# Splitting an output projection by token columns, reloading in smaller pieces, and moving four waits in a decoder-and-experts kernel

**Profile.** The page is one execution under the profiler, slowest core; times in us unless marked ns, Lnnn a source line. Parts: engine busy times, 40 slices in busy tenths (PEclk is TensorE's granted clock), DMA queues, the critical chain, the costliest instruction groups (busy, mean ns, idle before and its releaser), DMA issues.

```text
span 1375.2 us, 16670 instructions
## 1 busy us (share of the span) xinstructions
PE 1326.7 (96%) x6823; PEld 734.4 (53%) x6823; DVE 420.7 (31%) x1092; ACT 259.8 (19%) x586; POOL 37.1 (3%) x57
## 2 busy tenths in 40 slices
PE   9999997999999999999999999999999999999997
PEld 8888886888887444443443444433344343433343
DVE  3755465787312322121212121111212111212112
ACT  2113373375201210110110101101011010101102
POOL 0000012210000000000000000000000000000000
PEclk9999999999999999999999999999999999999999
DMA  9444446899898899999999999999999999999995
GB/s 250 153 137 144 152 163 209 267 324 312 245 299 328 324 411 415 429 433 430 428 433 429 431 432 430 429 434 430 427 433 431 428 430 435 428 431 432 430 421 190
DMA packets 93876, 488.93 MB, mean 356 GB/s; under 512 B 8505, under 2 KB 73529, under 8 KB 78297
## 3 DMA queue, kind: packets, MB, share of 16 engines
q1 hardware_dynamic: 84384, 460.46, 82.6%
q0 software_dynamic: 4608, 24.41, 5.1%
q10 hardware_dynamic: 4809, 2.98, 0.8%
HBM read 476.91 MB, written 11.19 MB: 355 GB/s over the span
## 4 chain that ended last, share of the span: by engine, by line
PE 71%; DMA 24%; DVE 2%; ACT 1%; issue 1%; ACTq 0%; POOLq 0%; POOL 0%; SPq 0%; DVEq 0%
PE bank L314 69%; DMA ring<-in_w_gate_up 9%; DMA plain_conv<-in_w_gate_up 9%; DMA ring<-in_w_down 3%; DMA plain_conv<-in_w_down 3%; PE bank L938 2%; DMA out<-plain_conv 1%; DVE ring L1633 0%; DVE plain_conv L1623 0%; ACT ring L697 0%; ACTq L665 0%; ACTq L663 0%; DVE ring L1620 0%; DVE plain_conv L1652 0%; POOLq L65 0%
## 5 line engine op out<-in xcount | busy, mean ns | idle before, releaser
L314 PE MATMUL bank<-ring,plain_conv 128*64 128x512 f32 (+1 forms) x1312 | 295.4, 591 | 10.8 <-DMA ring<-in_w_gate_up 10.7
L314 PE MATMUL bank<-exn,ring 128*128 128x264 f32 (+1 forms) x1168 | 263.3, 388 | 1.1 <-ACT ring L616 0.9
L314 PEld LDWEIGHTS bank<-exn,ring 128*128 128x128 f32 (+1 forms) x1168 | 218.0, 189 | 42.0 <-issue 4.7
L314 PE MATMUL bank<-plain_conv 128*64 128x512 f32 (+2 forms) x848 | 187.0, 591 | 9.5 <-DMA plain_conv<-in_w_gate_up 9.2
L314 PEld LDWEIGHTS bank<-ring,plain_conv 128*64 128x64 f32 (+1 forms) x1312 | 92.1, 137 | 186.6 <-issue 167.9
L314 PE MATMUL bank<-ring,exn 128*64 128x512 f32 x576 | 127.6, 595 | 1.9 <-DMA ring<-in_w_down 1.9
L314 PEld LDWEIGHTS bank<-plain_conv 128*64 128x64 f32 (+2 forms) x848 | 59.7, 139 | 126.8 <-issue 111.1
L1858 DVE TENSOR_TENSOR xT<-xT,bank 128x264 f32<-128x264 f32 x128 | 54.9, 429 | 222.8 <-PE bank L314 221.1
L1864 DVE TENSOR_SCALAR bank<-bank 128x512 f32<-128x512 f32 x31 | 21.7, 699 | 317.1 <-PE bank L314 317.1
L314 PE MATMUL bank<-plain_conv,exn 128*64 128x512 f32 (+1 forms) x422 | 99.9, 590 | 2.2 <-DMA plain_conv<-in_w_down 1.9
L847 ACT ACTIVATE exn<-bank 128x512 f32<-128x512 f32 x31 | 18.5, 597 | 412.9 <-DVE bank L1864 412.9
(11 more groups left out here) (294 smaller groups left out, 851.0 us busy)
## 6 DMA issues: line engine op xcount, KB each, us to landing
ring<-in_w_gate_up SPq DMA_DIRECT2D x35, 4096.0 KB, 38.4
plain_conv<-in_w_gate_up SPq DMA_DIRECT2D x23, 4096.0 KB, 39.9
ring<-in_w_down SPq DMA_DIRECT2D x16, 4096.0 KB, 39.8
plain_conv<-in_w_down SPq DMA_DIRECT2D x11, 4096.0 KB, 37.6
ring<-in_w_in SPq DMA_DIRECT2D x36, 1024.0 KB, 5.2
ring<-in_w_gate_up SPq DMA_DIRECT2D x8, 2048.0 KB, 10.6
ring<-in_w_down SPq DMA_DIRECT2D x5, 2048.0 KB, 9.5
ring<-in_w_proj_b SPq DMA_DIRECT2D x8, 1024.0 KB, 9.5
```

Of the source, the lines that this page charges most:

```text
L314: return nc.tensor.matmul(out, w, x, start=start, stop=stop)
```

**Old kernel.**

| what | before |
|---|---|
| time, median of three (lowest to highest) | 1377.3 us (1376.02 to 1378.33) |
| the profiled execution: time, span | 1376.96 us, 1375.2 us |
| granted TensorE clock, mean | 0.994 |
| TensorE busy (PE) | 1326.7 us, 96% |
| VectorE (DVE), ScalarE (ACT) busy | 420.7 us, 259.8 us |
| DMA, mean over the span | 356 GB/s |
| the chain that ended last | PE 71%, DMA 24%, DVE 2%, ACT 1% |
| 560 to 1360 us: PE busy, DMA | 773.09 us of 800, 427 GB/s |
| 436 to 440 us: DMA | 4 GB/s |
| 450 to 455, 455 to 460, 460 to 465 us: DMA | 213, 157, 311 GB/s |
| 470 to 480, 480 to 490 us: DMA | 401, 433 GB/s |

**Task.**

```python
u = rmsnorm(x, norm_mix)
proj = u @ w_in                                   # 1024 x 7200 and two gates of 1024
a = (gelu(lru_gate) * rg_lru(causal_conv(lru_x))) @ w_proj_a      # also final states
y = ssd_chunked(silu(causal_conv(xbc)), dt, A, state)             # also final states
b = (grouped_rmsnorm(y * silu(z)) * ssd_norm) @ w_proj_b          # 2048 -> 1024
x = x + (sigmoid(g_a) * a + sigmoid(g_b) * b) @ w_out             # 1024 -> 1024
# mixture of experts, 4 of 32 for each token
v = rmsnorm(x, norm_ffn)
logits = v @ w_router + b_router
gates = softmax(top_4(logits))
for e in experts:                                 # 12 MB of weights each
    gu = v[tokens of e] @ w_gate_up[e] + b_gate_up[e]             # 1024 -> 2048
    x[tokens of e] += gate * (swiglu(gu) @ w_down[e] + b_down[e]) # 1024 -> 1024
out = rmsnorm(x, norm_final)
```

**Modification.** The output projection goes in two passes over its eight tiles of weights: first the columns of tile 1 and the samples (136 columns), then those of tile 0 (128 columns), 16 steps `u` in all. The router's work for tile 1 and the samples is issued between the steps of the second pass; that of tile 0 comes after the last. The ranks now count tile 1 and the samples ahead of tile 0, and the number of passes is read from tile 0's last row. The first pair's tokens are gathered by parts, samples first, and the right half after one k-step of the first gate-up instead of two. Loads: unit 4's second half goes in two parts, the first as soon as `merged` is complete; unit 3 goes in four parts behind steps of the second pass; the first reload (unit 5 into place 0) goes in three pieces, the first after one k-step of the first gate-up (`half_used`), the others after k-steps 2 and 4. In the front, ScalarE takes one more tile ahead of the `dt_z` wait; its wait for `hl_stored` moves from ahead of the scan's first decay to ahead of the copy that writes over the stored rows; VectorE weighs groups 2 and 3 ahead of the first `differences`; and TensorE projects tile 7 of branch a behind the four broadcasts of the norm instead of ahead of them. Cut to its core:

```diff
@@ -402,11 +411,12 @@
             load_half(0, 4, 4, 0, unit_landed[4])
             sp.wait_ge(S["acc_ready"], 88)
             load_unit(0, 2, 2)
-            sp.wait_ge(S["acc_ready"], 92)
-            load_half(0, 3, 3, 0, unit_landed[3])
-            sp.wait_ge(S["acc_ready"], 96)
-            load_half(0, 3, 3, 1, half_landed[3])
-            load_half(0, 4, 4, 1, half_landed[4])
+            sp.wait_ge(S["merged_ready"], KT)
+            load_part(0, 4, 4, GB * NT - LOW, BIG, half_landed[4])
+            for r in range(4):
+                sp.wait_ge(S["acc_ready"], 98 + 2 * r)
+                load_part(0, 3, 3, SLOT * r, SLOT * r + SLOT, half_landed[3] if r >= 2 else unit_landed[3])
+            load_part(0, 4, 4, HALF, GB * NT - LOW, half_landed[4])
...
-                load_pair(p, 0, 0, first=5, split=(5,))
+                sp.wait_ge(S["half_used"], 2 * p + 1)
+                load_rows(0, 5, 0, 0, 2, unit_landed[0])
+                sp.wait_ge(S["w_used"], 2 * UNITS * PAIRS * p + 1)
+                load_rows(0, 5, 0, 2, 4, columns_landed[0])
+                sp.wait_ge(S["w_used"], 2 * UNITS * PAIRS * p + 2)
+                load_rows(0, 5, 0, 4, 8, half_landed[0])
                 load_pair(p, 0, 1, split=range(5))
                 for q in range(2, PLACES):
                     load_pair(p, 0, q)
...
@@ -627,11 +643,11 @@
             nc.scalar.activation(lt[1], lt[1], ACT.Exp, scale=-1.0).then_inc(S["lam_exp"], 1)
             act.wait_ge(S["heads_loaded"], 48)
             nc.scalar.activation(a_neg, a_log, ACT.Exp).then_inc(S["lam_exp"], 1)
-            take_tiles(4, LX)
+            take_tiles(4, LX + 1)
 
             act.wait_ge(S["dt_z"], 1)
             nc.scalar.activation(dtw[1], dtw[1], ACT.Exp, scale=-1.0).then_inc(S["dt_exp"], 1)
-            take_tiles(LX, LX + 4)
+            take_tiles(LX + 1, LX + 4)
 
             act.wait_ge(S["conv_done"], 1)
...
@@ -744,7 +760,6 @@
             act.wait_ge(emptied["s"], nth["hl"] + 1)
             act.dma_start(a["out_3"][0].rearrange("o (t c) -> (o t) c", c=P), h_out_t[0:KT, :]).then_inc(S["hl_stored"], 16)
             act.dma_start(a["out_7"][0].rearrange("b (t c) -> (b t) c", c=P), h_out_t[KT:KT * (1 + TS), :]).then_inc(S["hl_stored"], 16)
-            act.wait_ge(S["hl_stored"], 32)
             decay_between(0)
             for i in range(2 * GROUPS):
                 if i == 5:
@@ -769,6 +784,7 @@
...
+            act.wait_ge(S["hl_stored"], 32)
             take_tiles(first + 2, first + 3)
             act.wait_ge(bc_landed[1], 64)
...
+            def scale_u(t, h):
+
+                n = ROWS[t]
+                act.wait_ge(S["rstd_ready"], TURN[t])
+                scaled = u_tok[t][0:n, 512 * h:512 * h + 512] if t < 2 else us[32 * h:32 * h + n, :]
+                nc.scalar.activation(scaled.rearrange("n (s p) -> n s p", s=4),
+                                     p_u[t][h][0:n, :].rearrange("n (p s) -> n s p", s=4), ACT.Copy,
+                                     scale=rstd_u[0:n, t:t + 1]).then_inc(S["u_taken"], 1)
+
+            for t in (1, 2):
                 square_u(t, 0)
-            for t in range(3):
+            for t in (1, 2):
                 square_u(t, 1)
                 root_u(t)
             for h in range(2):
-                for t, n in enumerate(ROWS):
-                    act.wait_ge(S["rstd_ready"], t + 1)
-                    scaled = u_tok[t][0:n, 512 * h:512 * h + 512] if t < 2 else us[32 * h:32 * h + n, :]
-                    nc.scalar.activation(scaled.rearrange("n (s p) -> n s p", s=4),
-                                         p_u[t][h][0:n, :].rearrange("n (p s) -> n s p", s=4), ACT.Copy,
-                                         scale=rstd_u[0:n, t:t + 1]).then_inc(S["u_taken"], 1)
+                for t in (1, 2):
+                    scale_u(t, h)
+            square_u(0, 0)
+            square_u(0, 1)
+            root_u(0)
+            for h in range(2):
+                scale_u(0, h)
 
             def take_right(i, bank):
...
                 ins = mm(b[32 * g:32 * g + 32, 0:NT], ones[:, 0:32], rstd[:, g, :], True, True)
             ins.then_inc(filled, 1)
-            project(9, KT, lambda k: plain[:, GATE + k, :], 0, 5, 8)
+            project(9, KT, lambda k: plain[:, GATE + k, :], 0, 5, 7)
             pe.wait_ge(S["yr_ready"], 1)
             for g in range(GROUPS):
                 b = open_bank(f"gb{g}")
                 mm(b[:, 0:NT], ones[32 * g:32 * g + 1, :], y_rms[32 * g:32 * g + 1, :], True, True).then_inc(filled, 1)
+            project(9, KT, lambda k: plain[:, GATE + k, :], 0, 7, 8)
             project(10, 16, lambda k: yT[:, k, :], 8, ready=lambda k: (emptied["v"], nth[f"gb{k // 4}"] + 1) if k % 4 == 3 else (S["y_final"], 3 * (k // 4) + k % 4 + 1))
-            def logits_of(ks):
+            FIRST, OTHER = slice(0, P), slice(P, NT)
+
+            def logits_of(ks, w):
 
                 for k in ks:
...
-            pe.wait_ge(emptied["v"], sum(w == "v" for _, w in uses))
-            for t in range(KT):
-                project(12, KT, lambda k: plain[:, GA + k, :], 16, t, t + 1, ready=lambda k: (S["merged_ready"], k + 1))
-                if t == 5:
-                    pe.wait_ge(S["acc2_emptied"], KT + 4)
-                    pe.wait_ge(S["router_set"], 2)
-                    logits_of(range(4))
-                    for w in range(3):
-                        turn_u(w, 0, range(4))
-            pe.wait_ge(S["acc2_emptied"], 2 * KT - 1)
-            turn_u(0, 1, range(3))
-            turn_u(1, 1, range(3))
-            pe.wait_ge(S["acc2_emptied"], 2 * KT)
-            turn_u(0, 1, [3])
-            logits_of(range(4, KT)).then_inc(S["parts_filled"], 1)
-            turn_u(1, 1, [3])
-            pe.wait_ge(S["parts_taken"], 1)
-            for t, n in enumerate(ROWS):
-                ins = mm(p_logits[0:n, E * t:E * t + E], parts[:, P * t:P * t + n], one_of[:, 0:E], True, True)
-            ins.then_inc(S["logits_filled"], 1)
-            turn_u(2, 1, range(4))
-            keep_busy(p_rank0, 2)
-            pe.wait_ge(S["mark_ready"], 1)
-            mm(p_rank0[:, 0:E], before[:, :], mark[:, 0, :], True, True).then_inc(S["rank0_filled"], 1)
-            pe.wait_ge(S["u_taken"], 2)
-            keep_busy(p_first[0], 2)
-            pe.wait_ge(S["mark_ready"], 2)
-            mm(p_rank12[:, 0:E], ones[:, :], mark[:, 0, :], True, False).then_inc(S["fin_filled"], 5)
-            mm(p_rank12[:, 0:E], before[:, :], mark[:, 1, :], False, True)
-            mm(p_rank12[0:TS, E:2 * E], ones[:, 0:TS], mark[:, 0, :], True, False)
...
+                    ins = mm(p_logits[w][0:n, E * t:E * t + E], parts[:, P * t:P * t + n], one_of[:, 0:E], True, True)
+                ins.then_inc(S["logits_filled"], 1)
+
+            def project_out(u):
+
+                half, t = u // KT, u % KT
+                cols = FIRST if half else OTHER
+                if half == 0 and t % 2 == 0:
+                    pe.wait_ge(landed[t // 2], 16 * 12 + 16)
+                pe.wait_ge(S["acc2_emptied"], KT - 1 + u)
+                for k in range(KT):
+                    if u == 0:
+                        pe.wait_ge(S["merged_ready"], k + 1)
+                    w = stream[t // 2][:, 256 * k + P * (t % 2):256 * k + P * (t % 2) + P]
+                    ins = mm(ps[u % 2][:, cols], w, plain[:, GA + k, cols], k == 0, k == KT - 1)
+                ins.then_inc(S["acc_ready"], 1)
+
+            LEFT, RIGHT = range(4), range(4, KT)
...
+                for s in range(4):
+                    gather(p_first[0] if s >= 2 else p_early, [s], [2], s % 2 == 0, False)
+                    gather(p_first[1], [4 + s], [2], s == 0, False)
+
+            def begin_left():
+
+                gather(p_early, range(2), [1], False, False)
+                gather(p_first[0], range(2, 4), [1], False, False)
+
+            def finish_left():
+
+                gather(p_early, range(2), [0], False).then_inc(S["early_filled"], 1)
+                gather(p_first[0], range(2, 4), [0], False).then_inc(S["xt_filled"], 1)
+
+            def gather_right():
+
+                gather(p_first[1], RIGHT, [1], False, False)
+                gather(p_first[1], RIGHT, [0], False).then_inc(S["xt_filled"], 1)
+
+            pe.wait_ge(emptied["s"], sum(w == "s" for _, w in uses))
+            pe.wait_ge(emptied["v"], sum(w == "v" for _, w in uses))
+            for u in range(KT + 1):
+                project_out(u)
+            pe.wait_ge(S["acc2_emptied"], 2 * KT)
+            pe.wait_ge(S["router_set"], 2)
+            logits_of(range(KT), 1).then_inc(S["parts_filled"], 1)
+            turn_u(1, 0, range(4))
+            turn_u(2, 0, range(4))
+            project_out(KT + 1)
+            turn_u(1, 1, range(4))
+            turn_u(2, 1, range(4))
+            turn_logits(1, (1, 2))
+            for u in range(KT + 2, KT + 5):
+                project_out(u)
+            pe.wait_ge(S["mark_ready"], 1)
```

(123 more changed lines are left out.)

89 lines of the change are left out of this document (45 added, 44 removed).

**Effect.** Change in run time: -0.4%.

The changed kernel took 1372.0 us in the median of five executions (1369.5 to 1375.1), beside 1377.3 us before: a ratio of 0.996, 95% interval 0.9948 to 0.9973. It is 5.3 us faster, half of what was forecast, and its executions lie further apart (5.6 us) than those of the kernel before (2.3 us). The profiled execution took 1375.1 us and is the slowest of the five, so its rows show losses that not every execution has.

The account below looks back on a forecast made before the run. Bounds: the scan entry's wait for the state store and the start of continuous expert reloads. Gains of 7.6 + 1 + 1.9 + 1, about 11 us off 1377.3, gave 1366 us, range 1361 to 1371.

Parts of the forecast that it names:

- the hand-over to the experts: From TensorE's first gate-up to continuous expert reloads: distance shrinks from 16.2 to about 14.3 us, gate-up starts 1 us earlier.
- Nothing else there is as late: I take back all 7.6 us: Chunked scan's entry: with ScalarE's wait for the state store moved, TensorE's 7.61 us idle before the first matmul is regained.
- About 1 us more: Front: about 1 us gained from weighing ahead of the differences and from tile 7 behind the norm's broadcasts.
- This arrives whole: From the scan's entry to the experts: TensorE is busy throughout, so the front's gain reaches the experts undiminished.
- The start of the first gate-up, 1 us earlier by my estimate,: Router tail before the experts: first gate-up, at 452.93 us before, starts 1 us earlier, uncertain by 2 us.
- two passes cost nothing in columns: Output projection: splitting columns is free, as matmuls of 264 columns took 0.456 us each and of 128 columns 0.205.
- Router work between the tiles: Output projection: router work of tile 1 and the samples fills about 3 us between tiles.
- the way from the last tile to the first gate-up: Router tail: about 4 us of the 11.6 us between last projection tile and first gate-up go.
- The pieces of the first reload, 1.9 us,: Expert reloads: pieces and a shorter gather make them continuous about 14.3 us behind the first gate-up, gaining 1.9 us.
- The end is set by the point at which reloads become continuous: Experts: TensorE waits for DMA at 427 GB/s from 560 us, so the continuous reloads' start, 469.17 us, sets the end.

**Why the prediction was wrong in size.**

The forecast was 1366 us, 11 us less than before (11.5 as added up): 8.6 us from four moved waits in the front, and 2.9 us from the hand-over to the experts. The direction was right. The size was not: the kernel gained 5.3 us.

**The main cause.** By the medians the front gave 5.8 of its 8.6 us and the hand-over nothing of its 2.9. With the four moves of the front alone the kernel took 1372.0 us, the changed kernel 1371.6 and 1372.0 us in two sets, the kernel before 1377.3 to 1377.9. In the front the long wait hid the next one, for a broadcast. The hand-over, half of the diff and more, brought nothing in the median. The reason that the runs show is that the change also took out four filler matmuls of 128x320 from the router's tail, and in some executions TensorE's clock then falls from 2.4 to 1.2 GHz 5 us ahead of the first gate-up. With the fillers put back the changed kernel took 1367.1 us (1366.7 to 1368.7); with the fillers taken out of the kernel before, that one went from 1377.9 to 1382.2 us. In the profiles, one execution of each run, the clock fell in the tail in three of the four without fillers and in none of the four with them.

**"Nothing else there is as late: I take back all 7.6 us"** is the first step that failed: it said that no other input of the scan's entry comes nearly as late as the store. TensorE's idle ahead of the scan went from 7.61 us to 3.85, and to 3.54 us with the four moves alone. The first step of the scan did start about 9 us earlier, at 219.9 instead of 228.9 us. But its second step needs a broadcast of decays that GpSimd issues at 214.6 us, behind a state load of 1 MB and another broadcast of 512 KB, and that landed at 223.9 us; differences, exponential and product follow it, 4.5 us. Before, VectorE took that broadcast up at 228.65 us without a wait, because everything had waited for the store until 226.4 us (start, length, operation):

```profile
228.65 2.18 DVE L1642 SCALAR_TENSOR_TENSOR ring<-ring,small,cmask 128x128 f32<-128x128 f32 x8
```

The chain of waits names only the wait that ends last; the next one could be seen only in the queue of the broadcasts, which I had not read. With the broadcast issued two places earlier, the second step started without an idle at 223.7 us, and the third waited 2.16 us for its own.

**"About 1 us more" from the other three moves** was too small. Three idles of TensorE in the kernel before are gone after: 0.94 us ahead of a projection tile at 109.5 us (ScalarE's tile ahead of the `dt_z` wait), 0.78 us at 208.5 (the weighing ahead of the differences) and 0.66 us at 353.6 (tile 7 behind the norm's broadcasts): 2.4 us together. Only the last two had been meant, so it is luck that 0.9 us more brought the front nearer to its forecast. The rows of the kernel before (start, length, and in brackets the idle time before the row and what ended it):

```profile
109.52 5.80 PE L314 MATMUL bank<-exn,ring 128*128 128x264 f32 x25 [0.94 <-ACT ring L616]
...
208.48 5.55 PE L314 MATMUL bank<-ring 128*128 128x512 f32 x36 [0.78 <-DVE ring L1633]
...
353.63 57.20 PE L314 MATMUL bank<-ring 128*128 128x264 f32 x256 [0.66 <-DVE ring L1720]
```

**"This arrives whole"**, that TensorE is busy from the scan to the experts and loses nothing of the gain, failed by 1.1 to 1.5 us. Branch b's projection started 7.7 us earlier with the moves alone, the output projection 6.35 us: on the way TensorE waited 1.13 us for weights of branch b, and 1.4 to 1.5 us in the two profiles of the changed kernel. Those weights are queued behind 8 MB of expert weights. That the weights of branch b now hold TensorE is shown. SyncE's issue of the 4 MB just ahead of the last of them took 12.4 us with the moves alone and 10.5 before; why is not shown.

**The start of the first gate-up, 1 us earlier by my estimate,** came 0.1 us later where the clock held (42.4 us from the output projection's start, 42.3 before), within the 2 us that I had allowed. The step that two passes cost nothing in columns is wrong: their 128 matmuls took 30.3 us against 28.8 for the 64 of 264 columns, 0.237 us each and not 0.205. Router work between the tiles grew by 2.5 us (3 estimated), and the way from the last tile to the first gate-up fell from 11.6 to 7.7 us (4 estimated).

**The pieces of the first reload, 1.9 us,** held where the clock held: the reloads became continuous 13.9 us behind the first gate-up instead of 16.2, so 2.4 us. With the fall it was 16.4 us, and nothing was left.

**The step that failed most in the hand-over is one that I did not write:** that TensorE keeps 2.4 GHz when its fillers go. I had read the fillers as waste that fills a wait. In the profile with the fall TensorE did short matmuls for 3.5 us ahead of it (transposes, and tiles of 32 columns or 8 rows), all but without idle, and then ran at 1.2 GHz for 10 us: the first k-step took 3.68 us instead of 1.94. The same matmuls in the same order ran at 2.4 GHz in another execution of the same kernel, so they alone do not bring the fall; what decides between two executions is open. From the output projection's start to continuous reloads it took 59.4 us with the fall, 56.2 without, 58.5 before. So the hand-over alone is worth 2.3 us or costs 0.9 us, by the clock. With the fillers put back it took 57.4 us, a gain of 1.1 us. The Trainium skill, page "TensorE: Matmul & The Clock Gate", section "What's actually happening", states that there are two levels only and that a monitor of the array's recent busyness chooses. The stretches here agree on the levels, with 1.00 and 0.50 and nothing steady between them. The busy time of the profile did not warn of the choice: TensorE was busy for 1.95 of 2 us from 442 us and for 2.00 of 2 us from 444 us, and the clock fell within the latter.

**What held.** The end is set by the point at which reloads become continuous: in eight profiles from 1365 to 1381 us the rest of the span was 905.2 to 907.6 us. An execution of the changed kernel without the fall took 1368.5 us. Its output projection started 6.3 us earlier than before, and the way from there to continuous reloads was 2.3 us shorter.

**Open.** The fillers gained 4.5 us in the median, of which the tail explains 2.0 against an execution with the fall. Another 1.6 us between the profiles comes from the scan's entry, where the clock held in the execution with fillers and fell in the one without, 200 us ahead of them; whether that is chance is not known. How often the clock falls at either place is not known either, with one profile of each run. The earlier broadcast gained 3.3 us alone and nothing on top of the fillers.

**What to carry to other kernels.**

Before a long wait is taken out, look for the wait that would end next: list every input of the first and of the second step behind it, and read when each was issued and landed, for one that had been ready during the long wait may be late once it is gone. Treat matmuls that compute nothing as part of the schedule: when a stretch of small matmuls is rearranged, read the granted clock of the stretch in more than one execution before they are dropped. And where two profiles of one kernel differ by more than the gain in question, measure the halves of the change alone.

**What the runs showed of the hardware.**

- The clock fell although TensorE was hardly idle: busy for 3.95 of the 4 us from 442 to 446 us, it then ran at a granted clock of 0.50 for 10 us. In another execution of the same kernel the same matmuls ran at 1.00, also through 2 us in which TensorE was busy for 1.13. With four matmuls of 128x320 among them, 2.8 us of work, the clock was 1.00 in both profiles taken, and the five times lay within 2.0 us of each other instead of 5.4.
- A matmul of 128 or 136 columns with fresh weights took 0.237 us in the two passes (30.3 us for 128), against 0.45 us for 264 columns: half the columns cost 5% more than half the time.
- The broadcast (512 KB), issued behind a load of 1 MB and another broadcast, landed 9.3 us after its issue, in a stretch whose DMA share was 0.98. The Trainium skill, page "DMA: Bandwidth & Descriptors", section "Queues, rings and completion order", states that a DMA engine takes turns between the queues that have work for it; no run here shows how much of the delay is that and how much the load ahead of it in its own queue.
